# Loading a hybrid decoder layer's weight stream in pairs of units, with rows of 8 KB

## The chip, the cores and the metric

The kernel runs on 8 cores of one Trainium2 chip, with the same program on each and no traffic between them. A run's time is the device time of the slowest core in microseconds; less is better.

## The reference

One decoder layer on x (1, 512, 2048), float32. A combined projection feeds two branches: attention over a window of 128 with sinks and a position bias, and a gated linear recurrence (RG-LRU) behind a causal convolution of width 4.

```python
proj = x @ w_in
q, k, v, g_attn, x_rnn, g_rnn, m_attn, m_rnn = jnp.split(proj, SPLIT_POINTS, axis=-1)
attn = sliding_window_attention(q..., k..., v..., sinks, rel_bias)
y_attn = (attn * jax.nn.silu(g_attn)) @ w_attn_out
h = rg_lru(causal_depthwise_conv(x_rnn, conv_w, conv_b), w_r, b_r, w_i, b_i, lru_lambda)
y_rnn = (h * jax.nn.silu(g_rnn)) @ w_rnn_out
mixed = jax.nn.sigmoid(m_attn) * y_attn + jax.nn.sigmoid(m_rnn) * y_rnn
out = mixed @ w_out
return layer_norm(DEEPNORM_ALPHA * x + out, ln_g, ln_b)
```

## The kernel before

Each core makes 64 of the 512 output rows. Everything that belongs to its own 64 tokens (q, the gates, attention, the output projections) is computed for them alone; the input of the recurrence is computed for all 512 positions, as the state comes from the front. So every core reads nearly all weights from memory once, and they pass through on-chip memory as one stream.

The stream is a list of 256 units (`STREAM`). A unit is 128 partitions by 1024 numbers of float32, 4 KB in a row for each partition, 512 KB in all. There are four kinds:
- `("x", j)`: two k blocks of the transposed x, 8 units.
- `("kv", j)`: the weights of keys and values for two k blocks, 8 units.
- `("wx", t, h)`: the recurrence's input weights for channel block t (of 16) and half h of the k blocks, 32 units.
- `("own", g, k)`: one k block by 1024 columns of one of the own-token matmuls, 208 units.

Units lie in a ring of 16 places (`raw`). Behind it are 16 more (`raw_more`) that take the place of x when the recurrence's input matmuls of the last block are done. Which place a unit gets is worked out ahead of time: in the order of the stream each takes the place that comes free first (`free_after`), and `BEFORE_IT` names the unit that was there. Each place has a semaphore of its own (`raw_landed`).

SyncE alone issues the stream (line 371), in order: it waits until the unit before has been used (`slot_free`), then starts the transfer. Between them it issues the gate weights (128 KB for each block, lines 374 and 377) and some constants. ScalarE rounds x, kv and wx units to a high half (lines 419, 428, 436), and VectorE takes the rest as a low half (lines 604, 609, 614). TensorE reads the own units as they are (line 940).

TensorE's order is written out by hand (`STEPS`). Phase A, eight steps: as each x unit comes in, its matmuls for channel blocks 0 and 1 (lines 903 to 905). Phase K, eight steps: keys and values of the window (lines 912 to 921), and own units of q, 3, 3, 2 and 2 of them behind every second step. Then for each channel block 2 to 15 four steps: half of the block's input matmuls and the gates of the block before, a batch of five or six own units, the other half, another batch. At the end eight steps T with the rest of the recurrence's projection and the whole output projection. The low halves of wx are made as soon as the block before is done with the same buffer, so a block's second half is used half a block later than its first.

Of the kernel before, what the change touches and what calls it, by code (L numbers as in the profile page):

```python
# [12 lines left out]
P = 128  # L13
# [16 lines left out]
UK = 2  # L30
# [38 lines left out]

ITEMS, STREAM = [], []  # L70
# [27 lines left out]
DONE = {item: i + 1 for i, item in enumerate(ITEMS)}  # L98
AT = {item: s for s, item in enumerate(STREAM)}
# [43 lines left out]
SLOT, BEFORE_IT = [], []  # L143
free = [(-1, i, None) for i in range(RING)]
free += [(DONE["rec", KT - 1, k // HK], RING + k, ("rec", KT - 1, k // HK)) for k in range(KT)]
for item in STREAM:
    free.sort(key=lambda f: f[:2])
    _, slot, before = free.pop(0)
    SLOT.append(slot)
    BEFORE_IT.append(before)  # L150
    free.append((free_after(item), slot, item))
TURN = [SLOT[:s + 1].count(SLOT[s]) for s in range(len(STREAM))]
# [9 lines left out]
def hybrid_layer(nc, x_units, kv_units, wx_units, own_units, gate_units, lasting, passing, one_hot,  # L162
                 ln, out):
    with ExitStack() as ctx:
# [90 lines left out]
        raw_landed = [sem(f"raw_landed{i}") for i in range(RING + KT)]  # L255
# [44 lines left out]
        def raw_of(item):  # L300
            slot = SLOT[AT[item]]
            return raw[:, slot, :] if slot < RING else raw_more[:, slot - RING, :]

        def landed_sem(item):
            return raw_landed[SLOT[AT[item]]]

        def landed_count(item):

            return 16 * (TURN[AT[item]] - (SLOT[AT[item]] in SLOT[:3]))

# [17 lines left out]
        def _(sp_eng):  # L328
            def slot_free(s):

                before = BEFORE_IT[s]
# [5 lines left out]
                elif kind == "wx":  # L337
                    sp_eng.wait_ge(wx_lo_ready, wx_number(a, b))
# [5 lines left out]
            for s, item in enumerate(STREAM):  # L344
                kind, a, b = item
                if kind == "x":
                    src = x_units[a]
                elif kind == "kv":
                    src = kv_units[a]
                elif kind == "wx":  # L350
                    src = wx_units[2 * a + b]
                else:
                    src = own_units[OWN_UNITS.index(item)]
                if s == 0:

                    for piece in range(2):
                        cols = slice(S * piece, S * piece + S)
                        sp_eng.dma_start(raw_of(("x", 0, 0))[:, cols], x_units[0][:, cols]).then_inc(first_landed[piece], 16)
                        cols = slice(0, UK * P) if piece == 0 else slice(UK * P, UNIT)
                        for t in range(2):  # L360
                            sp_eng.dma_start(raw_of(("wx", t, 0))[:, cols], wx_units[2 * t][:, cols]
                                             ).then_inc(first_landed[2 + 2 * piece + t], 16)
                if s < 3:
                    continue
                if item == ("x", 6, 0):
                    sp_eng.dma_start(lasting_sb[:, :], lasting).then_inc(lasting_landed, 16)
                if item == ("kv", 1, 0):
                    sp_eng.dma_start(passing_sb[:, :], passing).then_inc(passing_landed, 16)
                    sp_eng.dma_start(one_hot_sb, one_hot).then_inc(passing_landed, 16)
                slot_free(s)  # L370
# [836 lines left out]
```

## Time and profile before

| | |
|---|---|
| Median of three runs | 449.88 us (449.81 to 450.84) |
| Profiled execution | 448.3 us, span of its slowest core 446.5 us |
| Spans of the eight cores | 443.7 to 446.5 us |
| TensorE busy | 429.2 us, 96% |
| VectorE, ScalarE busy | 195.1 us, 210.9 us |
| DMA | 139.73 MB, 313 GB/s over the span |
| Granted TensorE clock | 0.994 to 0.996 |

Times in the rows are microseconds from the span's start, on core 1, the slowest. "L940" is line 940 of the kernel. A line of a timeline has start and duration, the engine, the line, the operation, what it writes and reads, and in brackets how long the engine sat idle before it and what ended that. PE is TensorE, ACT is ScalarE, DVE is VectorE, SPq the queue of SyncE. A float32 matmul of an own unit appears as four records for the unit.

### The profile page before, as it was taken

The page shows a single profiled execution, that of the slowest core. Times are in us where ns is not written, and L with a number is a line of the kernel's source. Part 1 is how long each engine was busy: PE and PEld are TensorE (multiplying, and loading weights), DVE is VectorE, ACT ScalarE, POOL GpSimd, SP SyncE. Part 2 cuts the span into 40 slices and gives each one's busy share as a digit, 9 for nine tenths or more (in the row PEclk, how much of TensorE's full clock was granted, in tenths as well). Part 3 has the DMA queues.
Part 4 walks back from the last instruction along what each step waited for, and adds up shares of the span by engine and source line. Part 5 has one row for each costly group of instructions (what it writes and reads, how often), then busy time and mean ns, then how long its engine had stood idle before and what let it go on. Part 6 is the DMA issues. An engine that isn't in the chain of part 4 may idle for free.

```text
span 446.5 us, 5029 instructions; the slowest of 8 cores (443.7 to 446.5 us)
## 1 busy us (share of the span) xinstructions
PE 429.2 (96%) x1920; PEld 241.3 (54%) x1920; DVE 195.1 (44%) x300; ACT 210.9 (47%) x277; POOL 7.2 (2%) x17
## 2 busy tenths in 40 slices
PE   8899999999999999999999999999999999998983
PEld 4674546565555555565656555655555555643321
DVE  3656644546726351534444342625252525443003
ACT  4534159644655554635364544455455555671000
POOL 0000030000000001000000000000000000000000
PEclk9999999999999999999999999999999999999997
DMA  7999999999999999999999999999999999999991
GB/s 225 314 322 342 326 294 307 330 345 335 318 320 348 336 310 300 342 327 343 338 305 322 325 328 295 309 306 321 313 316 304 310 331 317 338 344 327 326 305 54
DMA packets 41043, 139.73 MB, mean 313 GB/s; under 512 B 4683, under 2 KB 7276, under 8 KB 41020
## 3 DMA queue, kind: packets, MB, share of 16 engines
q1 hardware_dynamic: 40220, 137.27, 94.6%
q0 software_dynamic: 800, 2.15, 1.9%
q8 instruction: 15, 0.25, 0.3%
q14 instruction: 8, 0.07, 0.0%
HBM read 138.56 MB, written 0.84 MB: 312 GB/s over the span
## 4 chain that ended last, share of the span: by engine, by line
PE 80%; DMA 12%; DVE 3%; ACT 2%; SPq 2%; issue 1%; DVEq 0%
PE own_bank L940 30%; PE xr_bank L903 13%; PE xr_bank L904 11%; PE xr_bank L905 11%; PE misc L940 5%; DMA raw<-kv_units 4%; DMA raw<-own_units 4%; DMA raw<-x_units 3%; PE gate_bank L951 2%; PE gate_bank L953 2%; PE gate_bank L952 2%; SPq L371 1%; PE own_bank L921 1%; PE misc L980 1%; DVE kv_lo L609 1%
## 5 line engine op out<-in xcount | busy, mean ns | idle before, releaser
L940 PE MATMUL own_bank<-raw,x_own 128*64 128x512 f32 x512 | 115.4, 596 | 0.0
L903 PE MATMUL xr_bank<-xt,wx_hi 128*128 128x512 f32 x240 | 97.6, 407 | 2.3 <-DVE xt L604 2.3
L904 PE MATMUL xr_bank<-xt,wx_hi 128*128 128x512 f32 x240 | 94.2, 392 | 0.0
L905 PE MATMUL xr_bank<-xt,wx_lo 128*128 128x512 f32 x240 | 93.8, 391 | 0.0
L940 PEld LDWEIGHTS own_bank<-raw,x_own 128*64 128x64 f32 x512 | 34.8, 137 | 67.0 <-issue 66.6
L903 PEld LDWEIGHTS xr_bank<-xt,wx_hi 128*128 128x128 f32 x240 | 45.2, 188 | 33.6 <-issue 21.3
L622 DVE SCALAR_TENSOR_TENSOR xc<-xr_bank,lasting_sb,xc 128x511 f32<-128x511 f32 (+2 forms) x48 | 35.9, 748 | 46.2 <-ACT xc L444 45.0
L614 DVE TENSOR_TENSOR wx_lo<-raw,wx_hi 128x1024 fp32r<-128x1024 f32 x29 | 35.4, 1222 | 46.0 <-ACT wx_hi L436 45.9
L905 PEld LDWEIGHTS xr_bank<-xt,wx_lo 128*128 128x128 f32 x240 | 45.2, 188 | 10.0
L904 PEld LDWEIGHTS xr_bank<-xt,wx_hi 128*128 128x128 f32 x240 | 45.3, 189 | 8.5
L463 ACT ACTIVATE rec<-gate_bank,lasting_sb 128x512 f32<-128x512 f32 x16 | 11.0, 688 | 81.2 <-PE gate_bank L953 81.2
L636 DVE TENSOR_TENSOR drive<-drive,xc 128x512 f32<-128x512 f32 x16 | 11.1, 693 | 72.3 <-ACT drive L464 72.3
L444 ACT ACTIVATE xc<-xr_bank,lasting_sb 128x512 f32<-128x512 f32 x16 | 12.4, 774 | 61.9 <-PE xr_bank L905 61.9
L436 ACT ACTIVATE wx_hi<-raw 128x1024 fp32r<-128x1024 f32 x29 | 30.2, 1043 | 1.8 <-DMA raw<-wx_units 1.8
L940 PE MATMUL misc<-raw,h_own 128*64 128x512 f32 x128 | 28.9, 596 | 1.8 <-DVE h_own L660 1.8
L463 ACT ACT_TABLE_LOAD x16 | 20.5, 1283 | 0.3
L472 ACT ACT_TABLE_LOAD x16 | 20.5, 1283 | 0.3
L480 ACT ACT_TABLE_LOAD x16 | 20.5, 1283 | 0.3
L653 DVE TENSOR_TENSOR_SCAN norm<-rec,drive 128x512 f32<-128x512 f32 x16 | 19.6, 1225 | 1.7
L940 PEld LDWEIGHTS misc<-raw,h_own 128*64 128x64 f32 x128 | 8.7, 137 | 18.8 <-issue 16.1
L428 ACT ACTIVATE kv_hi<-raw 128x1024 fp32r<-128x1024 f32 x8 | 8.4, 1055 | 19.0 <-DMA raw<-kv_units 13.9
L940 PE MATMUL own_bank<-raw,mixed_t 128*64 128x512 f32 x64 | 15.0, 598 | 2.2 <-DMA raw<-own_units 2.0
(148 smaller groups left out, 411.3 us busy)
## 6 DMA issues: line engine op xcount, KB each, us to landing
raw<-own_units SPq DMA_DIRECT2D x192, 512.0 KB, 13.1
raw<-wx_units SPq DMA_DIRECT2D x30, 512.0 KB, 12.6
raw_more<-own_units SPq DMA_DIRECT2D x16, 512.0 KB, 15.0
raw<-kv_units SPq DMA_DIRECT2D x8, 512.0 KB, 17.7
raw<-x_units SPq DMA_DIRECT2D x7, 512.0 KB, 13.8
gate_raw<-gate_units SPq DMA_DIRECT2D x16, 128.0 KB, 15.4
ln_gb<-ln POOLq DMA_DIRECT2D x4, 256.0 KB, 10.4
raw<-wx_units SPq DMA_DIRECT2D x2, 384.0 KB, 6.9
```

Of the source, the lines that this page charges most:

```text
L436: A(split_of(t)[0][:, h, :], raw_of(("wx", t, h)), ACT.Copy).then_inc(wx_hi_ready, 1)
L444: A(xc[:, t % 2, :], xr_bank[:, t % 2, :], ACT.Identity, scale=chan_sb[:, t, 3:4], bias=chan_sb[:, t, 4:5]).then_inc(conv_begun, 1)
L463: A(rec[:, t % NR, :], gate_bank[:, 0, :], ACT.Sigmoid, bias=chan_sb[:, t, 5:6]).then_inc(sig_r_ready, 1)
L472: A(decay_sq[:, :], rec[:, t % NR, :], ACT.Exp, scale=scales[:, 2, t:t + 1]).then_inc(decay_sq_ready, 1)
L480: A(norm[:, :], norm[:, :], ACT.Sqrt).then_inc(norm_ready, 1)
L614: V.tensor_tensor(lo[:, h, :], raw_of(("wx", t, h)), hi[:, h, :], ALU.subtract).then_inc(wx_lo_ready, 1)
L622: V.scalar_tensor_tensor(xc[:, t % 2, back:S], xr_bank[:, t % 2, 0:S - back], chan_sb[:, t, 3 - back:4 - back], xc[:, t % 2, back:S], ALU. ...
L653: V.tensor_tensor_scan(norm[:, :], rec[:, t % NR, :], drive[:, t % NR, :], 0.0, ALU.mult, ALU.add).then_inc(scan_done, 1)
L903: mm(bank, hi, xt[:, k, 0, :], start=(k == 0), stop=False)
L904: mm(bank, hi, xt[:, k, 1, :], start=False, stop=False)
L905: return mm(bank, lo, xt[:, k, 0, :], start=False, stop=(k == KT - 1))
L940: ins = mm(bank[rows], tokens[:, k, :], weights[:, CHUNK * n:CHUNK * n + CHUNK], start=(k == 0 and kind != "out"), stop=(k == last))
```

## The change

Two units that follow each other within their kind are loaded by one transfer: 1 MB, 8 KB in a row for each partition, stored so in memory. The ring's 16 places become eight pairs, `raw_more` eight more, and there is one semaphore for each pair; a pair is loaded when the last unit in the pair before has been used. Both halves of a channel block's wx are one pair, and in the stream they stand where its first half stood; for blocks 0 and 1, which are used together, a pair holds the same half of both. The first pieces (x 0, the first halves of blocks 0 and 1, x 1) are still loaded singly. The gate weights, which came behind certain kv and wx units, now come behind the pair that holds the unit at the same point of the stream (for block 0: behind kv 0 and 1).

```diff
-    if c == "A":
-        STREAM.append(("x", j, 0))
-        if j in (0, XU // 2 - 1):
-            STREAM += [("wx", t, int(j > 0)) for t in range(2)]
+    if c == "A":
+        if j == 0:
+            STREAM += [("x", 0, 0), ("wx", 0, 0), ("wx", 1, 0), ("x", 1, 0)]
+        elif j == XU // 2 - 1:
+            STREAM += [("wx", t, 1) for t in range(2)]
+        elif j % 2 == 0:
+            STREAM += [("x", j, 0), ("x", j + 1, 0)]
...
-        STREAM.append(("kv", j, 0))
+        if j % 2 == 0:
+            STREAM += [("kv", j, 0), ("kv", j + 1, 0)]
         if j == XU // 2:
-            STREAM.append(("wx", 2, 0))
+            STREAM += [("wx", 2, h) for h in range(2)]
...
-        if (c, j) != (KT - 1, 2):
-            STREAM.append(("wx", c, 1) if j == 0 else ("wx", c + 1, 0))
+        if j == 2 and c < KT - 1:
+            STREAM += [("wx", c + 1, h) for h in range(2)]
+        if j == 0:
+            GATES_BEHIND[STREAM[-1]] = c
...
+def load_of(item):
+    kind, a, b = item
+    if kind in ("x", "kv"):
+        return kind, a // 2, 0, a % 2
+    if kind == "wx":
+        return (kind, b, 0, a) if a < 2 else (kind, a, 0, b)
+    n = OWN_UNITS.index(item)
+    return kind, n // 2, 0, n % 2
...
+free = [(-1, i, None) for i in range(RING // 2)]
+for load in LOADS:
     free.sort(key=lambda f: f[:2])
     _, slot, before = free.pop(0)
-    free.append((free_after(item), slot, item))
+    SLOT[load], BEFORE_IT[load] = slot, before
+    free.append((free_after(LAST_OF[load]), slot, LAST_OF[load]))
...
+            for load in LOADS[2:]:
+                slot_free(load)
+                sp_eng.dma_start(pair_of(load), src).then_inc(raw_landed[SLOT[load]], 16)
```

By this order the stream reads, from kv on: kv 0 1, own 0 to 3, kv 2 3, own 4 5, kv 4 5, both halves of wx 2, own 6 7, kv 6 7, own 8 9. Before, it was kv 0 1, own 0 1 2, kv 2 3, own 3 4 5, kv 4, wx 2 first half, kv 5, own 6 7, kv 6 7, own 8 9, wx 2 second half.

## Rows read from the trace of the kernel before

**Rows 1.** The page: its head and its line on DMA packets
```profile
span 446.5 us, 5029 instructions; the slowest of 8 cores (443.7 to 446.5 us)
...
PE 429.2 (96%) x1920; PEld 241.3 (54%) x1920; DVE 195.1 (44%) x300; ACT 210.9 (47%) x277; POOL 7.2 (2%) x17
...
DMA packets 41043, 139.73 MB, mean 313 GB/s; under 512 B 4683, under 2 KB 7276, under 8 KB 41020
```
**Rows 2.** Busy time by stretch: stretch, length, engines, clock, DMA share, GB/s
```profile
50.00:66.00 16.00, 15.85 (x70) 7.07 (x66) 8.54 (x24) 6.26 (x9) 4.96 (x9) 1.00 1.01 309
...
90.00:150.00 60.00, 60.00 (x290) 36.01 (x288) 31.11 (x44) 32.49 (x53) 0.00 (x0) 1.00 1.00 333
...
390.00:420.00 30.00, 28.18 (x154) 10.89 (x152) 9.96 (x17) 9.84 (x13) 0.00 (x0) 1.00 1.00 335
420.00:440.00 20.00, 16.78 (x75) 4.80 (x71) 1.61 (x3) 0.00 (x0) 0.00 (x0) 1.00 0.72 239
```
**Rows 3.** Waits of SyncE's queue: total us, times, longest
```profile
SPq L371 <- PE own_bank L940: 170.6, 126, 7.2
```
**Rows 4.** DMA issues at 60 to 100, 250 to 300, 350 to 378 us: median to landing
```profile
raw<-own_units SPq DMA_DIRECT2D x19, 512.0 KB, 18.4
...
raw<-own_units SPq DMA_DIRECT2D x24, 512.0 KB, 9.4
...
raw<-own_units SPq DMA_DIRECT2D x16, 512.0 KB, 9.6
```
**Rows 5.** Timeline of ScalarE: high halves of x 2 to 5 and of kv 6
```profile
15.13 1.06 ACT L419 ACTIVATE xt<-raw 128x1024 fp32r<-128x1024 f32 x1 [2.75 <-DMA raw<-x_units]
16.40 1.06 ACT L419 ACTIVATE xt<-raw 128x1024 fp32r<-128x1024 f32 x1 [0.21 <-DMA raw<-x_units]
...
21.01 1.06 ACT L419 ACTIVATE xt<-raw 128x1024 fp32r<-128x1024 f32 x1 [0.32 <-DMA raw<-x_units]
22.98 1.06 ACT L419 ACTIVATE xt<-raw 128x1024 fp32r<-128x1024 f32 x1 [0.90 <-DMA raw<-x_units]
...
55.99 1.06 ACT L428 ACTIVATE kv_hi<-raw 128x1024 fp32r<-128x1024 f32 x1 [4.21 <-DMA raw<-kv_units]
```
**Rows 6.** Timeline of TensorE at the start: x 2, x 4, kv 7
```profile
17.64 0.50 PE L903 MATMUL xr_bank<-xt,wx_hi 128*128 128x512 f32 x1 [0.79 <-DVE xt L604]
23.52 0.50 PE L903 MATMUL xr_bank<-xt,wx_hi 128*128 128x512 f32 x1 [0.15 <-DVE xt L604]
...
61.11 0.39 PE L912 MATMUL misc<-kv_hi,xt 128*128 128x512 f32 x1
```
**Rows 7.** Waits of TensorE from 420 us on
```profile
PE own_bank L940 <- DMA raw<-own_units: 2.0, 4, 1.4
```
**Rows 8.** The chain that ended last, its last DMA: start, us
```profile
418.37 19.32 DMA raw<-own_units
```
**Rows 9.** Timeline of VectorE: low half of kv 7
```profile
59.16 1.22 DVE L609 TENSOR_TENSOR kv_lo<-raw,kv_hi 128x1024 fp32r<-128x1024 f32 x1
```
**Rows 10.** DMA in the first 10 us: 40 slices, queue with packets, MB, share
```profile
GB/s 0 0 0 0 0 0 25 213 287 344 123 70 70 102 8 8 16 0 49 78 119 61 111 205 258 352 402 430 406 414 410 418 434 365 360 328 479 418 389 459
...
q1 hardware_dynamic: 985, 2.05, 69.2%
```
**Rows 11.** DMA from 390 to 420 us: the same queue
```profile
q1 hardware_dynamic: 2756, 10.03, 100.1%
```
**Rows 12.** Timeline of TensorE: a batch of six own units, and the last
```profile
335.89 5.37 PE L940 MATMUL own_bank<-raw,x_own 128*64 128x512 f32 x24
...
437.83 1.08 PE L940 MATMUL own_bank<-raw,mixed_t 128*64 128x512 f32 x4 [0.18 <-DMA raw<-own_units]
```
**Rows 13.** Timeline of SyncE's queue: issues to the places behind the ring
```profile
380.49 13.10 SPq L371 DMA_DIRECT2D raw_more<-own_units  x16
```

More of the change, by code:

```diff
@@ L68 @@
 ATT = 3
+GATES_BEHIND = {("kv", 1, 0): 0, ("kv", XU // 2 + 1, 0): 1}
 ITEMS, STREAM = [], []
@@ L139, in free_after @@
     return DONE[item]
-SLOT, BEFORE_IT = [], []
-free = [(-1, i, None) for i in range(RING)]
-free += [(DONE["rec", KT - 1, k // HK], RING + k, ("rec", KT - 1, k // HK)) for k in range(KT)]
-for item in STREAM:
+def load_of(item):
[6 more added lines that the diff above has]
+    return kind, n // 2, 0, n % 2
+LOADS = []
+for item in STREAM:
+    if load_of(item)[:3] not in LOADS:
+        LOADS.append(load_of(item)[:3])
+LAST_OF = {load: [item for item in STREAM if load_of(item)[:3] == load][-1] for load in LOADS}
+SLOT, BEFORE_IT = {}, {}
+free = [(-1, i, None) for i in range(RING // 2)]
+free += [(DONE["rec", KT - 1, 2 * i // HK], RING // 2 + i, ("rec", KT - 1, 2 * i // HK)) for i in range(KT // 2)]
+TURN, turns = {}, {}
+for load in LOADS:
     free.sort(key=lambda f: f[:2])
     _, slot, before = free.pop(0)
-    SLOT.append(slot)
-    BEFORE_IT.append(before)
-    free.append((free_after(item), slot, item))
-TURN = [SLOT[:s + 1].count(SLOT[s]) for s in range(len(STREAM))]
+    SLOT[load], BEFORE_IT[load] = slot, before
+    turns[slot] = TURN[load] = turns.get(slot, 0) + 1
+    free.append((free_after(LAST_OF[load]), slot, LAST_OF[load]))
 def bank_turn(g):
@@ L328, in _, with slot_free @@
         def _(sp_eng):
-            def slot_free(s):
-                before = BEFORE_IT[s]
+            def slot_free(load):
+                before = BEFORE_IT[load]
                 if before is None:
@@ L342, in slot_free @@
                     sp_eng.wait_ge(items_done, DONE[before])
[L344 to L365, printed above, removed]
+            for piece in range(2):
+                cols = slice(S * piece, S * piece + S)
+                sp_eng.dma_start(raw_of(("x", 0, 0))[:, cols], x_pairs[0][:, cols]).then_inc(first_landed[piece], 16)
+                first, end = (0, UK * P) if piece == 0 else (UK * P, UNIT)
+                for t in range(2):
+                    sp_eng.dma_start(raw_of(("wx", t, 0))[:, first:end], wx_pairs[0][:, UNIT * t + first:UNIT * t + end]
+                                     ).then_inc(first_landed[2 + 2 * piece + t], 16)
@@ L366, in _ @@
+            sp_eng.dma_start(raw_of(("x", 1, 0)), x_pairs[0][:, UNIT:2 * UNIT]).then_inc(landed_sem(("x", 1, 0)), 16)
+            for load in LOADS[2:]:
+                kind, a, _ = load
+                src = {"x": x_pairs, "kv": kv_pairs, "wx": wx_pairs, "own": own_pairs}[kind][a]
+                if load == ("x", XU // 2 - 1, 0):
                     sp_eng.dma_start(lasting_sb[:, :], lasting).then_inc(lasting_landed, 16)
-                if item == ("kv", 1, 0):
+                if load == ("kv", 1, 0):
@@ L378, in _ @@
+                sp_eng.dma_start(pair_of(load), src).then_inc(raw_landed[SLOT[load]], 16)
+                for item, t in GATES_BEHIND.items():
+                    if load_of(item)[:3] == load:
+                        if t >= 2:
+                            sp_eng.wait_ge(gate_lo_ready, t - 1)
+                        sp_eng.dma_start(gate_raw[:, t % 2, :], gate_units[t]).then_inc(gate_landed[t % 2], 16)
             for p in range(2):
```

45 lines of the change are left out of this document (23 added, 22 removed).

## The prediction

> **What bounds the kernel now.** I read the page first: TensorE is busy for 429.2 of 446.5 us on the slowest core, and the DMA engines moved 139.73 MB in 41043 packets, all but 23 of them under 8 KB [rows 1]. Two resources are therefore close to full, and the view by stretch says which one leads where. From 90 to 150 us TensorE is busy for all 60 us while the DMA share is also 1.00. From 390 to 420 it is busy for 28.18 of 30 us, and from 420 to 440 for 16.78 of 20, with the DMA share falling to 0.72 because nothing is left to load [rows 2]. So the middle runs at TensorE's pace, and the two ends have to be looked at alone.
>
> In the middle a faster or slower load changes nothing as long as units land before they are used. SyncE waits there for places: 170.6 us in 126 waits are for the own matmuls to empty one [rows 3]. The time from issue to landing shows how much lies in the queue: 18.4 us from 60 to 100 us, 9.4 us from 250 to 300, 9.6 us from 350 to 378 [rows 4]. At about 1.6 us a unit (512 KB at 333 GB/s, [rows 2]) that is 11 units queued early, and 6 late, of 16 places. The rest have landed and lie ready.
>
> At the start TensorE runs on landings. The high halves of x units 2, 3, 4 and 5 begin at 15.13, 16.40, 21.01 and 22.98, most of them just after ScalarE stood idle for the DMA [rows 5]. TensorE starts unit 2 at 17.64 after 0.79 us of idling, and unit 4 at 23.52 after 0.15 [rows 6]: both 2.51 us after the landing. At the end it is the same: TensorE has waited 2.0 us in 4 waits for own units after 420 us [rows 7], and the chain ends with a DMA of 19.32 us issued at 418.37, which landed at 437.7 [rows 8].
>
> **The start, step by step.** The bytes and almost the whole order stay. What changes is that a unit is usable only when its pair has landed. x unit 2 waits for unit 3: 16.40 instead of 15.13, so TensorE starts it at 18.9 instead of 17.64. x unit 4 waits for unit 5: 22.98 + 2.51 = 25.5 instead of 23.52, which is 2.0 us later. Units 6 and 7 land well before TensorE gets to them. Phase A so ends 2.0 us late.
>
> In phase K the keys' weights move in the stream too. kv 1 comes directly behind kv 0 (the gate weights and the two small constants go behind it), which is free. kv 6 and 7 come as one transfer behind the own units 6 and 7 and behind both halves of channel block 2. The second half of block 2 was loaded after kv 7 and now lies ahead of it, so the pair is complete where kv 6 and two more units would have been. kv 6 was converted from 55.99 on, at its landing [rows 5]; two units at the 309 GB/s that 50 to 66 us show [rows 2], 1.70 us each, make 59.4. From the landing of kv 6 to the end of the low half of kv 7 it took 60.38 - 55.99 = 4.4 us [rows 5, 9]: two conversions, a gate conversion and xc's between them on ScalarE, and the same on VectorE. That gives 63.8 where TensorE began kv 7 at 61.11 [rows 6]: 2.7 us late, against the 2.0 us that phase A already costs. The larger counts, not the sum. kv 4 and 5 land one place (1.7 us) later than kv 4 did, and the softplus operations of VectorE lie between their two conversions; I put that at 1.6 to 2 us, inside what is late anyway. So TensorE leaves the start 2.7 us late if the DMA is no faster.
>
> **Is the DMA faster with 8 KB rows?** The trace has nothing of this kind, so I bound it. From above by packets: the queue's time was 69.2% of 16 engines for 10 us, 110.7 us for 985 packets and 2.05 MB, in the first stretch with its short rows, and 100.1% of 16 x 30 us, 480.5 us for 2756 packets and 10.03 MB, near the end [rows 10, 11]. Solved for both, a packet costs 0.030 us and a MB 39.8 us. Halving the 2756 packets would save 41 of 480 us, 8.6%. From below: nothing, and a loss is excluded only in so far as the same bytes go in fewer packets; if 8 KB rows are cut into 4 KB packets, it is nothing exactly. The nearest row stands close to the lower end. In the first stretch, with rows of 3 and 4 KB, slices reach 402 to 434 GB/s [rows 10]; rows of 4 KB run at 335 GB/s from 390 to 420 with the engines' share at 1.00 [rows 2]. What holds them at 335 is thus not the packet's own cost. I take 0.7%: kv 6 and 7 then land 0.35 us earlier and TensorE is 2.35 us late.
>
> The Trainium skill (HBM Reference, Specifications) says that two cores of one memory domain that stream together get about 358 GB/s each, while one alone reaches about 425. The trace agrees with both ends of it (434 GB/s for moments at the start, 335 sustained), and by that figure the most that any row size could add is 358 / 335, 7%.
>
> **The middle.** In steady state a pair is issued when its second unit has been used (0.88 us later: 24 matmul records of six units in 5.37 us [rows 12]), lands as two units, and a channel block's two halves are loaded together, so that one place of 16 is held half a block longer. Together some three units less of lead. From 60 to 100 us 11 units are queued and 4 or 5 landed, but TensorE is late by 2.35 us itself, which is 1.5 units back, and the queue's turn decides the landing as long as it is never empty; three fewer of 11 don't empty it. Later the lead is larger. I cost the middle at nothing; if that cover fails, each unit that comes late costs up to 1.6 us.
>
> **The end.** From SyncE's first issue to the 16 places behind the ring at 380.49 [rows 13] 32 units are left: 32 x 1.57 us (512 KB at 335 GB/s) is 50.2 us, so the unit ahead of them landed at 437.7 - 50.2 = 387.5, 7.0 us after that issue. The issue depends on TensorE (the first half of block 15), so it comes 2.35 us late, at 382.85. The work queued ahead of it shrinks, as places come free in pairs: between 3.1 us (one pair just issued) and 7.0 (as now). I take 5.1, as the row of 350 to 378 us still shows six units queued [rows 4], of which I take one away. The last pair lands at 382.85 + 5.1 + 49.85 (0.7% less than 50.2) = 437.8. Behind it stand two units rather than one: 0.1 + 1.76 us, so the last matmul ends at 439.7. TensorE by its own work would end at 438.9 - 2.0 + 2.35 = 439.2 (438.9 is the end of the last record group, 437.83 + 1.08 [rows 12], less the 2.0 us of waiting, which the late start absorbs). The later of the two is 439.7: 0.8 us after 438.9. What follows (statistics, output) is unchanged.
>
> **The sum.** 2.35 us lost at the start, 2.0 us of waiting at the end absorbed, 0.45 us back for the pair's granularity there: +0.8 us. The profiled execution took 448.3 us around its span of 446.5; the median of the runs is 449.88, and +0.8 on it is 450.7. The other cores' spans are up to 2.8 us shorter [rows 1], and they lose about the same, so core 1 stays the measure.
>
> **Rivals.**
> - *Rows are cut at 4 KB, or packets cost nothing* (the change of descriptors does not happen). Late 2.7, last pair at 383.2 + 5.2 + 50.2 = 438.6, end 440.5: +1.6, 451.5.
> - *Larger transfers are faster.* With the whole 8.6% of the packet sum, unit 5 lands near 22.0, TensorE is 1.0 us late, waits for nothing at the end: -2.0 + 1.0, 448.9. At 3% it is -0.6, 449.3. To fall below the edge of 0.3% (1.35 us, about what a measurement can tell from no change) the start would have to lose under 0.7 us, that is the rate gain more than the sum allows. For it: packets are most of what differs. Against it: the engines are held at 335 GB/s though they can do over 400. The Trainium skill (DMA: Bandwidth & Descriptors, Rules for kernel authors) asks for at least 1 MiB per DMA; by its fit of 2.0 us plus bytes over 436 GB/s a transfer alone would go from 164 to 238 GB/s. By that rule the time is this rival's; the queued 335 GB/s at 512 KB says that the fixed part is already hidden here.
> - *Slower: the end becomes the DMA's.* If the work queued ahead of the last 32 units does not shrink (7.0 us) and the rate stays, the last pair lands at 383.2 + 7.0 + 50.2 = 440.4 and the matmuls end at 442.3: +3.4, 453.3. It decides from the point where the last pair lands after 437.7 or so, where TensorE's own work ends. For it: the chain ends in this DMA already, and two units stand behind the last landing. Against it: queued work has to shrink when places free in pairs.
> - *The lead fails between 66 and 110 us*, where only 4 or 5 units are ready: two or three pairs late by 1 us or so, +2 to +4, 452 to 454. Against it: TensorE itself is late by then.
>
> **How the numbers follow.** Forecast 0.40; cut rows 0.15; faster transfers 0.15; the end 0.18; the lead 0.12. The range takes in the cut rows, most of the end's case and the gain of 8.6%: 448.7 to 453.3. Within 0.3% (448.5 to 451.2): most of the forecast, half of the gain, a little of the cut rows: 0.45. Slower: the end, the lead, most of the cut rows, and the upper part of the forecast: 0.45. Faster: 0.10.
>
> **What would show it.** Right: the packets near 21,000; conversions of x units 2 and 4 that begin 1 to 2 us later than now; TensorE's kv 7 near 63.5 us; no wait between 70 and 400; under 1 us of waiting for own units after 420; the GB/s of 390 to 420 within 2% of 335. Wrong: 350 GB/s there, a start that loses under 1 us, waits for own units before 400, or the last landing after 439.

## The result and the profile after

The changed kernel takes 455.23 us (median of five runs) beside 449.88 us of the kernel before on the same chip: a ratio of 1.012, with a 95% interval of 1.0091 to 1.015. Two of the five runs of the kernel before fell in a slower state of the chip (472.5 and 475.86 us) and are left out of both numbers. The changed kernel is slower, by some 5.4 us. The forecast was 450.7, with a range up to 453.3.

The page and the spans by core come first, as before:

```profile
span 454.5 us, 4903 instructions; the slowest of 8 cores (447.2 to 454.5 us)
...
PE 431.6 (95%) x1920; PEld 244.3 (54%) x1920; DVE 194.9 (43%) x300; ACT 210.4 (46%) x277; POOL 7.2 (2%) x17
...
PEclk9889999999999999999999999999999999999997
...
GB/s 110 327 344 320 339 323 240 327 315 342 336 332 321 321 270 281 272 357 353 331 340 286 329 309 340 275 337 295 330 344 283 306 311 323 321 340 343 335 339 50
DMA packets 22898, 139.71 MB, mean 307 GB/s; under 512 B 2667, under 2 KB 5260, under 8 KB 6748
```

The packets fell from 41043 to 22898 [rows 1], so the descriptors did change. The work of the engines is the same. The spans of the cores, which lay between 443.7 and 446.5, now spread over 7 us, and the slowest core is another one in other runs: something happens by core. The first slice moved 110 GB/s. The view by stretch, of core 2, the slowest:

```profile
0.00:10.00 10.00, 6.23 (x14) 2.96 (x14) 1.71 (x3) 1.91 (x2) 0.20 (x4) 1.00 0.62 76
10.00:20.00 10.00, 5.05 (x12) 3.68 (x12) 4.84 (x8) 4.13 (x6) 0.00 (x0) 0.95 1.03 347
20.00:30.00 10.00, 9.96 (x32) 7.98 (x33) 6.91 (x10) 6.01 (x6) 0.00 (x0) 0.70 1.01 330
...
90.00:150.00 60.00, 60.00 (x287) 34.79 (x287) 34.74 (x51) 33.04 (x54) 0.00 (x0) 1.00 0.99 329
...
390.00:420.00 30.00, 28.18 (x153) 12.84 (x153) 13.76 (x22) 15.86 (x21) 0.00 (x0) 1.00 1.00 338
420.00:440.00 20.00, 17.69 (x82) 5.62 (x78) 0.70 (x1) 0.00 (x0) 0.00 (x0) 1.00 1.00 343
440.00:454.00 14.00, 6.42 (x28) 2.23 (x28) 4.19 (x10) 0.20 (x1) 0.00 (x0) 0.83 0.27 108
```

The middle is unchanged: TensorE is busy for all of 90 to 150. From 390 to 420 the rate of this core is 338 GB/s; core 1, the core of [rows 2], has 333 where it had 335, and the mean of the eight cores is 337 where it was 333. The loss sits in the first 30 us and after 420. The same view of the kernel before has this for its first 10 us, on the same core:

```profile
0.00:10.00 10.00, 7.65 (x17) 4.17 (x18) 3.18 (x7) 3.71 (x6) 0.20 (x4) 1.00 0.71 192
```

So 192 GB/s became 76, with nearly the same busy share of the DMA engines (0.71 and 0.62): the queues were occupied but delivered less than half. The timeline of ScalarE on core 2 shows what that did. Its rows are the first half of x 0, the first weights, x 1, and the pairs x 2 and 3, and x 4 and 5:

```profile
8.04 0.63 ACT L432 ACTIVATE xt<-raw 128x512 fp32r<-128x512 f32 x1 [6.02 <-DMA raw<-x_pairs]
10.20 0.42 ACT L437 ACTIVATE wx_hi<-raw 128x256 fp32r<-128x256 f32 x1 [1.53 <-DMA raw<-wx_pairs]
...
17.53 1.06 ACT L441 ACTIVATE xt<-raw 128x1024 fp32r<-128x1024 f32 x1 [2.45 <-DMA raw<-x_pairs]
20.60 2.00 ACT L441 ACTIVATE xt<-raw 128x1024 fp32r<-128x1024 f32 x2 [2.01 <-DMA raw<-x_pairs]
...
26.99 2.01 ACT L441 ACTIVATE xt<-raw 128x1024 fp32r<-128x1024 f32 x2 [1.10 <-DMA raw<-x_pairs]
```

And the timeline of TensorE on the same core: the first matmuls of x 0, the first two of x 1 and one after 5.7 us more, and the first matmul of keys, which is where phase A ends:

```profile
11.22 0.77 PE L925 MATMUL xr_bank<-xt,wx_hi 128*128 128x512 f32 x1 [3.00 <-DVE wx_lo L620]
...
20.04 0.80 PE L925 MATMUL xr_bank<-xt,wx_hi 128*128 128x512 f32 x1 [3.76 <-DVE xt L626]
20.63 0.63 PE L926 MATMUL xr_bank<-xt,wx_hi 128*128 128x512 f32 x1
...
25.75 0.47 PE L926 MATMUL xr_bank<-xt,wx_hi 128*128 128x512 f32 x1
...
41.95 0.39 PE L934 MATMUL misc<-kv_hi,xt 128*128 128x512 f32 x1
```

TensorE waits 3.00 us for the first weights and 3.76 us for x 1, and then, from 20 to 26 us, its matmuls last 0.63 us where they last 0.39 later: the granted clock of 20 to 30 is 0.70, a mean of time at the full 2.4 and time at 1.2 GHz, right after a stretch in which TensorE was busy for 5.05 of 10 us. The first matmuls of x also last 0.63 us, until 15.2 us here. That is so in the kernel before as well (the rows by stretch show a clock of 1.00 for it, but the records of the clock on this core start only at 12.5 us there and at 15.7 us here):

```profile
11.71 0.63 PE L904 MATMUL xr_bank<-xt,wx_hi 128*128 128x512 f32 x1
...
12.55 0.39 PE L903 MATMUL xr_bank<-xt,kv_hi 128*128 128x512 f32 x1
```

What is new on this core is that the lower level lasts longer at first and comes back after the wait for x 1. Idle time is paid for twice there, and this is the core that sets the time of the execution.

The end, on core 1: SyncE's issues to the places behind the ring, and to the ring, then the last DMA in the chain that ended last:

```profile
383.88 8.77 SPq L394 DMA_DIRECT2D raw_more<-own_pairs  x8
392.69 19.69 SPq L394 DMA_DIRECT2D raw<-own_pairs  x8
```
```profile
410.86 31.04 DMA raw<-own_pairs
```

The last pair landed at 410.86 + 31.04 = 441.9, which is 58.0 us after the places opened; before, 437.7 - 380.5 = 57.2 us [rows 8, 13]. TensorE's waits on core 1, and its last two groups of own matmuls:

```profile
PE own_bank L962 <- DMA raw<-own_pairs: 2.8, 2, 2.5
```
```profile
434.63 7.07 PE L962 MATMUL own_bank<-raw,mixed_t 128*64 128x512 f32 x24 [2.47 <-DMA raw<-own_pairs]
442.04 1.94 PE L962 MATMUL own_bank<-raw,mixed_t 128*64 128x512 f32 x8 [0.33 <-DMA raw<-own_pairs]
```

TensorE arrives 3.4 us late here and still waits 2.8 us, where it waited 2.0 [rows 7].

One core says little, as the start differs from core to core. So from here on I use times of the profiled execution of each kernel, each a mean over its eight cores, worked out from the traces: the first matmul of x, which can't come before some 8.2, as TensorE runs warm-up matmuls until then in every kernel; the first matmul of keys (A ends); from it to the last one of keys (phase K); from SyncE's first issue to `raw_more` to the last landing; from there to the end of the last own matmul. "Output" is the start of the first own matmul of the output, 26.8 us after the issue in every kernel. All microseconds. A ratio is to the kernel before on the same chip, with its 95% interval.

| Kernel | first x | A ends | K | output | opening to last landing | to last matmul | ratio |
|---|---|---|---|---|---|---|---|
| before | 8.4 | 33.8 | 27.2 | 406.2 | 56.2 | 1.2 | 1 |
| after | 10.8 | 37.9 | 27.3 | 410.4 | 57.0 | 2.1 | 1.012 (1.0091 to 1.015) |
| e5 after again | 10.3 | 38.2 | 27.2 | 410.6 | 56.5 | 2.1 | 1.0141 (1.0116 to 1.0166) |
| e1 after, firsts from 4 KB rows | 8.2 | 35.1 | 27.2 | 407.6 | 57.0 | 2.1 | 1.0057 (1.0044 to 1.0069) |
| e3 after, firsts packed | 8.2 | 36.4 | 27.1 | 408.7 | 57.0 | 2.1 | 1.0087 (1.0075 to 1.0099) |
| e2 before, firsts from 8 KB rows | 8.2 | 35.9 | 27.0 | 408.2 | 55.6 | 1.2 | 1.0035 (1.0015 to 1.0055) |
| e4 before, firsts packed | 8.2 | 34.5 | 27.1 | 406.8 | 55.8 | 1.2 | 1.0017 (1.0 to 1.0034) |
| e6 pairs of places only | 8.4 | 34.3 | 27.3 | 406.9 | 59.0 | 1.2 | 1.0073 (1.0049 to 1.0096) |
| e7 start single | 8.4 | 33.8 | 28.6 | 407.7 | 57.3 | 2.1 | 1.0054 (1.0031 to 1.0077) |
| e8 end single | 8.4 | 35.5 | 27.1 | 407.8 | 58.9 | 1.2 | 1.0081 (1.006 to 1.0101) |
| e9 before, end in pairs | 8.5 | 34.2 | 27.1 | 406.5 | 55.0 | 1.3 | 0.9995 (0.9978 to 1.0012) |
| e10 before, places in pairs | 8.4 | 34.3 | 27.1 | 406.6 | 57.5 | 1.2 | 1.0021 (1.0006 to 1.0036) |
| e16 before, order only | 8.4 | 34.1 | 27.5 | 406.9 | 56.6 | 1.2 | 1.0008 (0.9994 to 1.0021) |
| e11 after, x and weights small | 8.2 | 35.6 | 27.1 | 407.9 | 56.9 | 2.1 | 1.0085 (1.0062 to 1.0108) |
| e13 after, x small | 8.2 | 37.0 | 27.1 | 409.3 | 56.5 | 2.1 | 1.0117 (1.0097 to 1.0137) |
| e14 after, weights small | 8.3 | 36.8 | 27.1 | 409.1 | 57.1 | 2.2 | 1.0092 (1.0072 to 1.0112) |
| e15 after, unread tensor | 9.3 | 36.8 | 27.1 | 409.1 | 57.2 | 2.1 | 1.0123 (1.0106 to 1.014) |
| e12 single, half of 8 KB rows | 10.7 | 37.7 | 30.1 | 414.6 | 61.7 | 1.3 | 1.0347 (1.0323 to 1.0371) |

From before to after the output starts 4.2 us later and the last matmul ends 1.7 us later still, as a mean: 5.9 us, of which the start is 4.2. By ratio it is 5.4 us of 450.

Phase A ends 4.1 us later. Of that, 2.3 us is TensorE waiting ahead of the first matmul of x, 0.7 us is waiting behind it, and 1.1 us is clock: the same 96 matmuls take 25.2 us instead of 24.1. A second stretch at 1.2 GHz within the first 40 us shows on none of the eight cores in the kernel before and in e1, on one in the changed kernel, on five in e5 and e2, and on six in e3.

### The profile page after: what moved, and what is told of

It reads as the page before. It is cut to its first block, busy times and chain, and to the rows that moved or that the text cites. A ratio compares the mean times of both kernels' runs of the same rounds, so it can differ in the third digit from the quotient of the medians.

```text
span 454.5 us, 4903 instructions; the slowest of 8 cores (447.2 to 454.5 us)
## 1 busy us (share of the span) xinstructions
PE 431.6 (95%) x1920; PEld 244.3 (54%) x1920; DVE 194.9 (43%) x300; ACT 210.4 (46%) x277; POOL 7.2 (2%) x17
## 2 busy tenths in 40 slices
DMA packets 22898, 139.71 MB, mean 307 GB/s; under 512 B 2667, under 2 KB 5260, under 8 KB 6748
## 4 chain that ended last, share of the span: by engine, by line
PE 84%; DMA 9%; ACT 2%; DVE 2%; SPq 1%; issue 1%; DVEq 0%; ACTq 0%
PE own_bank L962 28%; PE xr_bank L925 14%; PE xr_bank L926 13%; PE xr_bank L927 13%; DMA raw<-own_pairs 7%; PE misc L962 5%; DMA raw<-x_pairs 3%; PE gate_bank L973 2%; PE own_bank L943 2%; PE gate_bank L975 2%; PE gate_bank L974 2%; PE misc L934 1%; SPq L382 1%; PE misc L935 1%; PE misc L936 1%
## 5 line engine op out<-in xcount | busy, mean ns | idle before, releaser
L644 DVE SCALAR_TENSOR_TENSOR xc<-xr_bank,lasting_sb,xc 128x511 f32<-128x511 f32 (+2 forms) x48 | 35.9, 748 | 46.2 <-ACT xc L466 45.0
L927 PEld LDWEIGHTS xr_bank<-xt,wx_lo 128*128 128x128 f32 x240 | 45.7, 190 | 10.2
L466 ACT ACTIVATE xc<-xr_bank,lasting_sb 128x512 f32<-128x512 f32 x16 | 12.4, 774 | 61.9 <-PE xr_bank L927 61.9
```

The costliest lines, as they stand in the source:

```text
L466: A(xc[:, t % 2, :], xr_bank[:, t % 2, :], ACT.Identity, scale=chan_sb[:, t, 3:4], bias=chan_sb[:, t, 4:5]).then_inc(conv_begun, 1)
L644: V.scalar_tensor_tensor(xc[:, t % 2, back:S], xr_bank[:, t % 2, 0:S - back], chan_sb[:, t, 3 - back:4 - back], xc[:, t % 2, back:S], ALU. ...
L927: return mm(bank, lo, xt[:, k, 0, :], start=False, stop=(k == KT - 1))
```

## The experiments

**First series: are the first pieces' rows the loss at the start?** x 0, x 1 and the first halves of weight blocks 0 and 1 are loaded singly in both kernels, but in the changed one they are cut out of 8 KB rows.

e1, the changed kernel with these four units from a tensor with 4 KB rows:

```diff
-... x_pairs[0][:, cols]).then_inc(first_landed[piece], 16)
+... firsts[0][:, cols]).then_inc(first_landed[piece], 16)
-... wx_pairs[0][:, UNIT * t + first:UNIT * t + end]
+... firsts[1 + t][:, first:end]
-... x_pairs[0][:, UNIT:2 * UNIT]).then_inc(landed_sem(("x", 1, 0)), 16)
+... firsts[3]).then_inc(landed_sem(("x", 1, 0)), 16)
```

> The changed kernel, but x 0, x 1 and the first halves of wx 0 and 1 come from a tensor with rows of 4 KB, as before; nothing else moves. Pitch theory (a first piece of 1 to 3 KB out of a row of 8 KB is slow to read): the first pieces land as before, TensorE's first x matmul at 8.2 to 9.0 us instead of 9.5 to 12.5, phase A ends 2.0 us later than before (35 to 36.5) instead of 35 to 42, and the time is 2 to 3 us under the changed kernel's 455.2, about 452.5. Theory of the large transfers behind (the 8 KB rows queued behind the first pieces slow them) and theory of chance: no change, 455.

Measured: 1.0057. Its first 10 us on core 2, where the changed kernel had 76 GB/s:

```profile
0.00:10.00 10.00, 8.01 (x18) 4.51 (x19) 3.35 (x7) 4.10 (x6) 0.20 (x4) 1.00 0.70 214
```

The first matmul of x starts at 8.2 on every core, phase A ends 2.8 us earlier than in the changed kernel, and the end is as late as there. That is what the pitch theory expected (the pitch is the length of a row in memory). About half of the loss is the way in which four units of 256 are read.

e2, the kernel before with the same four units cut out of 8 KB rows, from two small tensors:

```diff
-... x_units[0][:, cols]).then_inc(first_landed[piece], 16)
+... x_first[:, cols]).then_inc(first_landed[piece], 16)
-... wx_units[2 * t][:, cols]
+... w_first[:, UNIT * t + cols.start:UNIT * t + cols.stop]
```

> The kernel before, but the same four units come out of rows of 8 KB (x 0 beside x 1, wx 0 beside wx 1), still in pieces and transfers of the old sizes. Pitch theory: the first pieces land 2 to 4 us later, TensorE's first x matmul at 10 to 12 us instead of 8.2 to 8.9, the time 2 to 3 us over the kernel before. Theory of the large transfers behind, and chance: no change, ratio 1.000.

Measured: 1.0035, between the expectations. The first matmul of x is not late (8.2), yet phase A ends 2.1 us later. It does so on one core of each couple: at 37.3 to 38.9 on cores 1, 3, 5 and 7, at 32.8 to 35.0 on the others. The late cores wait 3.5 to 5.3 us for x 1, and behind the wait the clock is at its lower level again. On core 1:

```profile
16.75 0.79 PE L903 MATMUL xr_bank<-xt,wx_hi 128*128 128x512 f32 x1 [3.46 <-DVE xt L604]
17.34 0.63 PE L904 MATMUL xr_bank<-xt,wx_hi 128*128 128x512 f32 x1
```

As a mean, waiting in phase A is 1.3 us more than in the kernel before, and the matmuls take 1.1 us more. Rows of 8 KB alone cost something, but are not the whole of what e1 gave back.

e3 and e4, each first piece without gaps in a tensor of its own, in the changed kernel and in the one before:

```diff
-... x_pairs[0][:, cols]).then_inc(first_landed[piece], 16)
+... first_x[piece]).then_inc(first_landed[piece], 16)
-... wx_pairs[0][:, UNIT * t + first:UNIT * t + end]
+... (first_b if piece else first_a)[t]
```

> The changed kernel with every first piece in a tensor of its own, its rows of 1, 2 or 3 KB without gaps. Pitch theory: at least as good as rows of 4 KB (452.5), and better if what counts is how far the pieces are spread: first x matmul at 7 to 8 us, 451.5. Large transfers behind: 455.

> The kernel before with every first piece packed in the same way. Pitch theory: first x matmul at 7 to 8 us instead of 8.2 to 8.9, phase A 0.5 to 1.5 us shorter, time 0 to 1 us under the kernel before, as the end waits for the DMA that the ring paces. Other theories: ratio 1.000.

Measured: 1.0087 and 1.0017, both worse than expected. Packing is no better than plain 4 KB rows in either kernel. In e3 phase A ends 1.3 us later than in e1, and 1.0 us of that is matmuls at the lower clock.

**Second series: what is the rest?** e5 is the changed kernel again, for its ratio beside the others.

> The changed kernel itself, unaltered, so that the loss and its parts are read on one chip in one series. Every theory expects a ratio near 1.012 to the kernel before (1.0091 to 1.015 on its own chip).

Measured: 1.0141, its A and end as in the first execution.

Both executions, and e12 below, have something in common that no expectation names. Of each couple of cores (0 and 1, 2 and 3, 4 and 5, 6 and 7) one is later than the other: in the changed kernel cores 1, 2, 5 and 7 with the first matmul of x at 11.2 to 12.4, beside 9.5 to 10.2 on their partners; in e5 cores 0, 2, 4 and 7 with 10.7 to 11.2, beside 9.5 or 9.6. On all the late ones SyncE issues x 1 only at 5.1 to 5.8 us, as on core 2 of the changed kernel, and on their partners, and in the kernel before and e1 on every core, at 3.5:

```profile
5.41 1.46 SPq L384 DMA_DIRECT2D raw<-x_pairs  x1
```

Whether the two cores of a couple hold each other up is not tested here: no run leaves one of them out.

e6 has the changed order and pairs of places, but each unit has a transfer and a semaphore of its own and comes from 4 KB rows:

```diff
-                sp_eng.dma_start(pair_of(load), src).then_inc(raw_landed[SLOT[load]], 16)
+                    for h in range(2):
+                        sp_eng.dma_start(pair_of(load)[:, UNIT * h:UNIT * h + UNIT], units[2 * a + h]
+                                         ).then_inc(raw_landed[2 * SLOT[load] + h], 16)
```

> The changed kernel's order and its pairs of places, but every 512 KB unit as a transfer and a semaphore of its own, out of units stored with 4 KB rows as before. Theory 'landing' (what is left of the loss once the first pieces are stored as before, 0.57%, comes from both units of a pair landing together: x 2 with x 3, x 4 with x 5, and the last pair): ratio 1.000 to 1.002, the first A units' conversions within 0.5 us of the kernel before, own-unit waits after 420 back to 2.0 us. Rival 'places' (a place comes free only when both units of the pair are used, so that transfers are issued in bursts and the part after the 380 us release ends late): ratio 1.003 to 1.004, A at the times of the kernel before, waits after 420 still above 3 us.

Measured: 1.0073. The start is back (A ends 0.5 us from the kernel before), but the end is the worst so far. Waits from 420 us on, on its slowest core:

```profile
PE own_bank L985 <- DMA raw<-own_units: 4.0, 8, 0.9
```

The rival has the direction right: with the changed order and pairs of places alone the end is late, and more than expected (1.003 to 1.004), 59.0 us from opening to last landing for 56.2. The theory that the remaining loss is the joint landing falls for the end.

e7 has the same edit for x and the second halves of weight blocks 0 and 1 alone, and the first pieces from 4 KB rows.

> The changed kernel with the first pieces, all x units and the second halves of weight blocks 0 and 1 as 512 KB transfers from 4 KB rows; kv, the rest of the weights and the own units still in pairs. My prediction had kv 7 come 2.7 us late of itself, hidden where phase A is later than that. If that holds, phase A ends as in the kernel before, but TensorE's idle time between 35 and 70 us rises from about 1 to 3 us, and the ratio stays near 1.0057, the value with only the first pieces undone. If the start is worth its own 2.0 us and kv nothing, the ratio falls to 1.001 to 1.003.

Measured: 1.0054. This is the test of my step in phase K, and it is as the first theory says, at half the size. Phase A ends at 33.8, as in the kernel before and 1.3 us ahead of e1; phase K takes 28.6 us instead of 27.2; the output starts at 407.7 as in e1 (407.6). TensorE's waits between 35 and 70 us on core 3, where the kernel before waited 1.1 us once:

```profile
PE misc L957 <- DVE kv_lo L654: 2.6, 3, 1.1
```

What phase A wins the keys' pair takes: the larger counts, not the sum.

e8 has the single transfers for the last 32 units alone. Unlike what the expectation says, its first pieces also came from 4 KB rows, so its start has to be compared with e1.

> The changed kernel with only its last 32 own units (the weights of the output, 16 loads) as 512 KB transfers of their own from 4 KB rows, in the same places and order; the start as in the changed kernel. Theory 'landing': the waits for own units after 420 fall by about 1 us, and the ratio by 0.002 against the changed kernel in the same series (1.010 for 1.012). Rival 'places and backlog': the last transfer lands at the same time (the part after the release is 32 units at one rate), and the ratio stays within 0.001.

Measured: 1.0081, and against e1 (1.0057, on another chip) it is no gain. The last landing to the last matmul is 1.2 us instead of 2.1, as in every kernel with single units there; but the last landing comes 1.9 us later after the opening (58.9 for 57.0), so that the last matmul ends 1.0 us later after it. Both expectations missed this. The row by stretch says why. e8 from 420 to 435, and e1, each on its slowest core:

```profile
420.00:435.00 15.00, 13.15 (x58) 3.66 (x54) 0.70 (x1) 0.00 (x0) 0.00 (x0) 1.00 1.00 316
```
```profile
420.00:435.00 15.00, 12.67 (x60) 4.14 (x58) 0.70 (x1) 0.00 (x0) 0.00 (x0) 1.00 1.00 351
```

Both have the DMA share at 1.00; with pairs of 8 KB rows the same queue delivers more (as a mean over the cores 343 for 313 GB/s). Over all of the last 32 units the difference is smaller: from the landing of the unit ahead of them, 50.6 us singly (the same in before, e6 and e8, within 0.1) and 48.9 us in e1, 49.4 in the changed kernel: 2 to 3%.

**Third series: a version from that, and the two open parts.** e9 is the kernel before with 30 of the last 32 units in pairs:

```diff
+                if item in PAIR:
+                    slot_free(s + 1)
...
+                    sp_eng.dma_start(both.rearrange("p u n -> p (u n)"), own_tail[(s - 224) // 2]).then_inc(landed_sem(item), 16)
+                    continue
```

> The kernel before, with only 30 of its last 32 units (the output's weights) as 15 transfers of two units out of 8 KB rows, into places that lie side by side, and the last two units alone. In the runs so far the last 32 units took 50.6 us from the landing of unit 224 where they came one by one (before, and the two kernels with a single-unit end) and 48.9 to 49.4 us where they came in pairs, while own units were used 0.9 us later after the last landing. Theory 'pairs are a little faster when the queue is never empty': the last unit lands 1.3 to 1.8 us earlier against the first matmul that uses mixed_t, nothing is added elsewhere: ratio 0.996 to 0.998, so faster than both kernels. Rival 'the rate is the same': ratio 0.999 to 1.001.

Measured: 0.9995, with an interval that holds 1. The last landing comes 1.2 us earlier after the opening, a little under what was expected, but the ratio, which goes by the slowest core, shows no gain that can be told from nothing. The cores themselves do gain: over all the runs behind the ratio the mean of the eight spans is 444.1 us for 445.0, 0.95 us less, give or take 0.3; the slowest core of a run gains 0.4. Waits from 420 on, slowest core:

```profile
PE own_bank L955 <- DMA raw<-own_tail: 2.8, 2, 1.8
```

e10 is the kernel before whose SyncE issues in twos from unit 48 on:

```diff
                 slot_free(s)
+                if s >= 48 and s % 2 == 0:
+                    slot_free(s + 1)
```

> The kernel before, stream order and single transfers unchanged, but from unit 48 on SyncE issues a unit of even number only when the place of the next one is free too. Theory 'places': with places that come free two by two more is still to land when the extra places open at 380 us (in the runs so far 56.2 us of transfer from there in the kernel before, 59.0 us with places in pairs and single transfers), so the end comes 2 to 3 us later: ratio 1.004 to 1.007. Rival 'the order of the stream (the two halves of a weight block one behind the other) does it, or the tail hides it': ratio 0.999 to 1.002.

Measured: 1.0021. Opening to last landing is 57.5 us, 1.3 more than before. Waits from 420 on, slowest core:

```profile
PE own_bank L942 <- DMA raw<-own_units: 3.7, 6, 1.2
```

The direction is that of the theory, the size half of what I expected and half of what e6 shows; the ratio itself lies at the edge of the rival's 0.999 to 1.002. The mean of the eight spans is 1.15 us longer than before, give or take 0.2, so the loss is real.

e16 is the kernel before with the changed stream order only:

```diff
-            STREAM.append(("wx", c, 1) if j == 0 else ("wx", c + 1, 0))
+        if j == 2 and c < KT - 1:
+            STREAM += [("wx", c + 1, h) for h in range(2)]
```

> The kernel before with only the order of its stream changed as in the changed kernel: both halves of a weight block one behind the other, with the gate's DMA behind what stood ahead of them; single transfers, single places. Theory 'the order costs the other half at the end': from the first matmul that uses mixed_t to the last 32.0 us instead of 30.7, ratio 1.002 to 1.004. Rival 'the order is free and pairs of places with it are worth more than alone': 30.4 to 31.0 us, ratio 0.999 to 1.001.

Measured: 1.0008, and 56.6 us: 0.4 us more. From the first matmul that uses mixed_t to the last it is 31.1 us (30.7 before), so the rival is nearer: the order costs little alone. Places 1.3 and order 0.4 make 1.7 of the 2.8 us that e6 shows; the other 1.1 us, the two together or a difference of chips, stays open.

How places act shows in what was still to land ahead of the last 32 units when the extra places opened, in us from the opening to the landing of the unit or pair ahead of them, as a mean over the cores: 5.6 before, 5.9 in e16, 6.6 in e10, 8.3 in e6, 8.1 in e1 and 7.6 in the changed kernel.

e11, e13 and e14 take the first pieces of the changed kernel from small tensors of the same 8 KB rows: x and weights, x alone, weights alone; e15 leaves them and declares an unread 2 MB tensor ahead.

```diff
-... x_pairs[0][:, cols]).then_inc(first_landed[piece], 16)
+... x_first[:, cols]).then_inc(first_landed[piece], 16)
-... wx_pairs[0][:, UNIT * t + first:UNIT * t + end]
+... w_first[:, UNIT * t + first:UNIT * t + end]
```

> The changed kernel with its first pieces still out of 8 KB rows, but from two small tensors of their own instead of the first pair of the big ones; 1 MB transfers behind them. In the kernel before, the same layout of the first pieces delayed them not at all (first x matmul at 8.15). Theory 'pitch together with large transfers behind': the first matmul of x stays 1.4 to 3 us late (9.5 to 11.2), ratio 1.011 to 1.014. Rival 'where the tensor lies': first matmul at 8.15 to 8.8, ratio 1.005 to 1.007, as with 4 KB rows.

> The changed kernel with units x 0 and x 1 out of a small tensor of their own with the same 8 KB rows; the first weights still out of the first pair of the big one. If the x tensor is what is slow, the first matmul of x comes at 8.2 to 8.8 us and the ratio is 1.008 to 1.009, as with both alone (1.0085); if it is the weights' tensor, it stays at 9.5 to 11 and the ratio at 1.011 to 1.014.

> The changed kernel with weight units 0 and 1 out of a small tensor of their own with the same 8 KB rows; x 0 and x 1 still out of the first pair of the big one. The other half of e13: if the weights' tensor is what is slow, first matmul at 8.2 to 8.8 us and ratio 1.008 to 1.009; if x's, first matmul at 9.5 to 11 and ratio 1.011 to 1.014.

> The changed kernel with one 2 MB tensor that nothing reads declared ahead of the others, so that every tensor may lie elsewhere in memory. Theory 'where a tensor lies decides, not its size or rows': the first matmul of x moves by over 1 us on most cores (to about 8.2) and the ratio to 1.008 to 1.009. Rival 'the address does nothing': first matmul at 9.5 to 11, ratio 1.011 to 1.014.

Measured: 1.0085, 1.0117, 1.0092 and 1.0123. With both apart the first matmul is on time, as the rival says, and the ratio stays above the rival's 1.007. With either one apart it is on time too, where I had expected one of the two to be the cause. But A still ends at 37.0 and 36.8, and with both at 35.6. A first matmul at 8.2 says only that its data came before the warm-up ended; behind it TensorE waits 1.2 to 1.8 us more in the three than in the kernel before, and its matmuls of phase A take 0.9 to 1.9 us more, at the lower clock. Core 2 in the first 10 us, of e11 and of e13, each between the 76 and the 214 GB/s above:

```profile
0.00:10.00 10.00, 8.01 (x18) 4.49 (x19) 2.60 (x7) 3.28 (x5) 0.20 (x4) 1.00 0.71 140
```
```profile
0.00:10.00 10.00, 8.01 (x18) 4.23 (x19) 2.47 (x5) 2.63 (x4) 0.20 (x4) 1.00 0.62 100
```

So both tensors have a share and the row length is not all of it. With an unread tensor ahead the first matmul comes at 9.3 instead of the 10.3 of e5, which neither expectation has, and the ratio can't be told from that of e5. Why pieces out of the large tensors are slower than the same rows in small ones I can't say.

e12 is the changed kernel with each pair as two transfers, each of 4 KB out of every 8 KB row:

```diff
+                        sp_eng.dma_start(pair_of(load)[:, UNIT * h:UNIT * h + UNIT], src[:, UNIT * h:UNIT * h + UNIT]
```

> The changed kernel with every pair as two 512 KB transfers of 4 KB out of each 8 KB row, from the same big tensors, places in pairs, each unit with its own semaphore. Theory 'pitch together with large transfers behind': nothing large is behind the first pieces, so the first x matmul is back at 8.15 to 8.8 and the ratio near 1.007, as with single transfers out of 4 KB rows. Rival 'reads of half a row are slow': first matmul 9.5 to 11, ratio 1.011 or more.

Measured: 1.0347. The rival holds (1.011 or more, first matmul at 9.5 to 11), and by far more than I had in mind; the theory of large transfers behind falls. It differs from e6 (1.0073) in nothing but where in memory the pieces and halves lie; both move the same bytes in 41043 packets. Core 2, 20 to 60 us, of e12 and of e6:

```profile
20.00:60.00 40.00, 36.82 (x156) 22.36 (x156) 22.47 (x44) 12.86 (x15) 0.76 (x1) 1.00 1.01 312
```
```profile
20.00:60.00 40.00, 38.89 (x168) 23.53 (x166) 25.25 (x48) 16.67 (x21) 4.47 (x9) 1.00 1.00 330
```

With the DMA engines fully busy in both, half rows bring 5% less here, phase K takes 30.1 us and the output starts 7.7 us later than in e6. Nothing large is queued behind e12's first pieces, and they are late all the same (10.7): large transfers behind them are not the cause.

## Why the prediction was wrong

The sign of the sum was right and its size was not: +0.8 us forecast, some +5.4 us measured by ratio. The sign was luck in part. The forecast is +2.35 us at the start and -1.55 us at the end; the runs show +4.2 us at the start, most of it from pieces that the forecast left where they were, and +1.7 us at the end. By its own steps:

- *Packets* fell to 22898, near the 21,000. Right; the rival of cut rows is out.
- *The DMA's rate.* 333 for 335 GB/s from 390 to 420 on core 1, 337 for 333 as a mean over the cores, inside the 2%. The fit of packets and bytes, which allowed 8.6%, falls. In that stretch the queue spent 480.5 us on 2756 packets [rows 11], and in the changed kernel, on the same core, as much on half of them:

```profile
q1 hardware_dynamic: 1373, 9.96, 99.4%
```

  99.4% of 16 x 30 us is 477.1 us, 47.9 us for each MB, as before. Over the last 32 units the 0.7% was too low: they took 2 to 3% less (e1 and changed against before, e6, e8). This was worth 1.2 to 1.7 us at the end, not the 0.35 us forecast there. The Trainium skill's rule of at least 1 MiB per DMA (DMA: Bandwidth & Descriptors, Rules for kernel authors), from which the faster rival took support, points the right way by those 2 to 3%; the step from 164 to 238 GB/s that the prediction worked out for a transfer alone does not appear in this full queue. The gain was used up by the places.
- *The first pieces: the step that failed at the start.* The prediction noted that they were still loaded singly and moved their landing not at all. They are read out of a different layout, and cost 2.8 us of the 4.2 (the output in the changed kernel and in e1: 410.4 and 407.6), nearly all of it waiting ahead of the first matmul of x; 0.4 us is the clock at its lower level on the cores that idled. Why that layout is slow to read is open.
- *Phase A and the pairs of x.* Forecast 2.0 us; A of e1 ends 1.3 us later than A of before and e7. On the slowest core of the changed kernel the step doesn't show at all: after x 1, TensorE of core 2 has no wait for x.
- *Phase K.* Forecast 2.7 us instead of, not on top of, A's. e7 shows the mechanism (1.3 us from A given back by K, the same output time), at 1.4 us. I overstated A's step by half and K's by a factor of two. TensorE began kv 7 at 64.5 us on core 1, near the 63.5 that was to show the forecast right; that is luck, as the late first pieces made it so. In e1, without them, kv 7 begins 1.3 us later than before, as a mean.
- *The middle at nothing.* Right: TensorE is busy for all of 90 to 150, and its waits between 70 and 420 us on core 1 are the same two in both kernels, 1.8 and 0.8 us.
- *The end: the second step that failed.* "The work queued ahead of it shrinks" to 5.1 us, and the 2.0 us of waiting are absorbed. On core 1 the pair ahead of the last 32 units landed 7.9 us after the opening, not 5.1; in the kernel before its unit landed after 7.2. As a mean over the cores the work ahead grew from 5.6 to 7.6 us. The waiting was not absorbed: 2.8 us where it was 2.0, though TensorE came 3.4 us late. I took queued work to fall when places free later; but what counts is how much of the stream has not landed at that moment, and places that free later make that more. Single transfers with pairs of places and the changed order (e6) show it bare, +2.8 us; the faster transfers take 2.0 back; the second unit behind the last landing adds 0.9, where 0.45 net was forecast. Sum +1.7.

The rival "the end becomes the DMA's" was nearest to the mechanism there (it kept 7.0 us queued and had the matmuls end 3.4 us late; on core 1 they ended 5.1 us late), with a chance of 0.18. The case of the first pieces had none, and the range ended at 453.3 for want of it.

By the time of the slowest core no part of the change won anything on this kernel: e9, the one that keeps only what is faster, can't be told from the kernel before, though its cores took 0.95 us less as a mean.

## What to carry to other kernels

When a layout of data in memory changes, list every transfer that reads it, those too that the code leaves alone, and cost the first ones by hand: TensorE has nothing else to do while it waits for them, and on some cores here the wait was followed by a stretch at half the clock. Where a loader ends on the DMA's critical path, count the bytes that have not landed when the last places open, not the time in the queue. Joining transfers joins buffers too, and a pair of places holds its bytes longer than two places do; if the queue is full anyway, larger transfers have little to pay for that. And where the slowest of eight cores sets the time, look at every core: a gain of 1 us on the mean core can vanish, and a start that is late on one core of a couple counts in full.

## What the hardware showed that I had not expected

- Two transfers that each read 4 KB out of every 8 KB row make this kernel 2.7% slower than the same transfers out of 4 KB rows (1.0347 and 1.0073), with the same number of packets.
- A queue at a DMA share of 0.62 delivered 76 GB/s in the first 10 us. The changed kernel on core 2:

```profile
q1 hardware_dynamic: 519, 0.76, 62.1%
```

  The kernel before on the same core:

```profile
q1 hardware_dynamic: 950, 1.92, 71.4%
```

  That is 99.4 us of 16 engines' time for 519 packets, 0.19 us each, against 114.2 us for 950, 0.12 us each, though the packets of the changed kernel are the smaller ones (1.5 KB for 2.0 KB). The busy share of the DMA is occupancy, not work.
- The same first pieces, in the same 8 KB rows, are there before the warm-up ends out of a small tensor and over 2 us late out of a large one (e11 and the changed kernel: 8.2 and 10.8 for the first matmul). The cause is open.
- Where these pieces are late, one core of each couple is later than the other, by 1.0 to 2.9 us, in all twelve couples of the changed kernel, e5 and e12, and SyncE's issues stall on it (x 1 at 5.1 to 5.8 us instead of 3.5). The cause is open.
- Rows of 8 KB in pairs took 2 to 3% less time than single rows of 4 KB over the last 32 units (48.9 and 49.4 us for 50.6); from 390 to 420 us the two can't be told apart (e1 with 341 and e6 with 339 GB/s, as means over the cores).
